# Layer norms by single chunks, without the matmuls nobody reads

### What does this kernel compute?

```python
x = layer_norm(ALPHA * x + 0.5 * mod[:, 0, 2] * y, ln_g[l, 0], ln_b[l, 0])
h = modulate(x, mod[:, 1, 0], mod[:, 1, 1])        # x * (1 + scale) + shift
proj = h @ mix_w_in[l]
...
def layer_norm(x, g, b):
    mu = jnp.mean(xf, axis=-1, keepdims=True)
    var = jnp.mean(jnp.square(xf - mu), axis=-1, keepdims=True)
    return (xf - mu) * lax.rsqrt(var + LN_EPS) * g + b
```

### Which lines change?

All groups become single chunks. In `apply`, VectorE splits the chunk two in front, then centres, then scales. `busy` is gone, the second totals close behind chunk 6 where it was chunk 3, the next part's last tile is taken behind chunk 5 where it was behind group 2, and ScalarE runs a Sqrt on one constant column ahead of the norm. The stores at the end go by single chunks.

```diff
-GROUPS = ((0, 1), (1, 2), (2, 4), (4, 6), (6, 8))
-GROUP_OF = (0, 1, 2, 2, 3, 3, 4, 4)
+GROUPS = tuple((k, k + 1) for k in range(DC))
-BUSY = (10, 8, 12, 6, 6)
...
@@ ScalarE, apply
+                eng.activation(eps_t[:, 3:4], eps_t[:, 0:1], ACT.Sqrt)
                 square_last(norm, 0)
                 mean_squared(norm, 0)
                 deviation(norm, 0)
...
@@ TensorE, after_norm
                         for k in range(DC):
-                            if k in [g[0] for g in GROUPS]:
-                                if n == 0 and not before_it:
-                                    busy(BUSY[GROUP_OF[k]])
-                                eng.wait_ge(s_nlo, len(GROUPS) * p.idx + GROUP_OF[k] + 1)
+                            eng.wait_ge(s_nlo, DC * p.idx + k + 1)
                             pair(0, p, k)
...
-                            if p in norm.parts and k == 3 and closing:
+                            if p in norm.parts and k == 6 and closing:
                                 close(norm, closing.pop(0))
...
@@ VectorE, scaled
-                if j and g < 2:
-                    centred(norm, j, g)
...
@@ VectorE, apply
                 for j, part in enumerate(parts):
-                    for g in range(len(GROUPS)):
+                    for g in range(DC):
+                        if g > 2 and norm.next:
+                            split_part(norm, part, g - 2)
+                        if j or g > 1:
+                            centred(norm, j, g)
+                        if g == 2 and norm.next:
+                            split_part(norm, part, 0)
                         scaled(norm, j, g)
-                        if 1 <= g < 4:
-                            centred(norm, j, g + 1)
-                        if norm.next and g:
-                            split_part(norm, part, g - 1)
-                        if g == 2 and j + 1 < len(parts):
+                        if g == 5 and j + 1 < len(parts):
                             last_tile(ln, j + 1)
                     if norm.next:
-                        split_part(norm, part, 4)
+                        split_part(norm, part, DC - 2)
+                        split_part(norm, part, DC - 1)
```

More of the change, by code:

```diff
@@ L329, in build @@
         aff_ctx = place("aff_ctx", [P, 2 * DC], F32, after("aff_lat"))
-        eps_t = place("eps_t", [P, 3], F32, after("aff_ctx"))
+        eps_t = place("eps_t", [P, 4], F32, after("aff_ctx"))
         nmax = place("nmax", [P, HEADS], F32, after("eps_t"))
@@ L1025, in _ @@
             for part in sched[-1][1].parts:
-                for g, (k0, k1) in enumerate(GROUPS):
+                for k0, k1 in GROUPS:
                     eng.wait_ge(s_fin, DC * (part.idx - sched[-1][1].parts[0].idx) + k1)
@@ L1029, in _ @@
                        .then_inc(s_out, 16)
-            eng.wait_ge(s_out, 16 * 2 * len(GROUPS))
+            eng.wait_ge(s_out, 16 * 2 * DC)
         @block.gpsimd
@@ L1099, in modulated @@
                                 continue
-                            eng.wait_ge(s_v, len(GROUPS) * part.nidx + GROUP_OF[k] + 1)
+                            eng.wait_ge(s_v, DC * part.nidx + k + 1)
                         eng.tensor_scalar(h32[:, k, part.cs], x[:, k, part.cs], g[:, k:k + 1], b[:, k:k + 1], ALU.mult,
@@ L2092, in pair @@
                                 mm.then_inc(s_tile, 1)
[L2094 to L2099, removed]
                     for n, p in enumerate(parts):
@@ L3166, in scaled @@
                 x, n = X[part.st][:, k0:k1, part.cs], k1 - k0
-                if j and g < 2:
-                    centred(norm, j, g)
                 eng.wait_ge(s_rstd, 2 * part.nidx + 2)
-                eng.wait_ge(s_u, len(GROUPS) * part.nidx + g + 1)
+                eng.wait_ge(s_u, DC * part.nidx + g + 1)
                 eng.tensor_tensor(x, x, rstd[part.st][:, part.cs].unsqueeze(1).broadcast_to([P, n, HALF]), ALU.mult)\
```

### What did one profiled run look like?

How to read it: one execution, slowest core, us unless ns; L and a number is a source line. 1 busy time by engine, 2 the same in 40 slices (tenths; PEclk the granted TensorE clock), 3 DMA queues, 4 the chain that set the end, 5 groups by cost and what they waited for, 6 DMA issues and landing times.

```text
span 3889.1 us, 49746 instructions
## 1 busy us (share of the span) xinstructions
PE 3761.7 (97%) x19930; PEld 3185.9 (82%) x19930; DVE 2337.0 (60%) x2937; ACT 1759.5 (45%) x2718; POOL 469.8 (12%) x499
## 2 busy tenths in 40 slices
PE   8999999999999999999998988999999999999998
PEld 6888877888888888788877778888888887888886
DVE  4555676644564667777435489675655457865335
ACT  2444434533453544446333178454453245854223
POOL 1000301200110011120013100140000231112001
PEclk7999999999999999999999999999999999999999
DMA  4554212344444432135322011213332112322221
GB/s 182 207 214 168 93 65 72 145 151 173 148 162 148 170 109 84 37 118 199 127 71 88 12 30 30 83 62 123 130 130 98 49 57 67 68 74 87 98 98 65
DMA packets 71653, 417.44 MB, mean 107 GB/s; under 512 B 8976, under 2 KB 12176, under 8 KB 30480
## 3 DMA queue, kind: packets, MB, share of 16 engines
q1 hardware_dynamic: 70176, 408.20, 29.9%
q10 hardware_dynamic: 1264, 6.29, 0.4%
HBM read 393.49 MB, written 2.10 MB: 102 GB/s over the span
## 4 chain that ended last, share of the span: by engine, by line
PE 85%; DVE 10%; ACT 3%; issue 1%; POOL 1%; DMA 0%; ACTq 0%; DVEq 0%; POOLq 0%
PE ps L2025 26%; PE ps L2026 25%; PE ps L2027 25%; DVE nmax L3808 2%; PE ps L2722 1%; DVE gp_lo L3825 1%; PE ps L2098 1%; DVE w_lo L2828 1%; DVE mp_lo L3825 1%; DVE gprob L3820 1%; PE ps L2253 1%; ACT w_hi L1309 1%; DVE mprob L3820 1%; PE ps L2462 1%; DVE rstd_lat L3148 0%
## 5 line engine op out<-in xcount | busy, mean ns | idle before, releaser
L2025 PE MATMUL ps<-h_hi,w_lo 128*128 128x512 f32 (+2 forms) x2872 | 1082.1, 377 | 31.7 <-DVE h_lo L3181 11.1
L2027 PE MATMUL ps<-h_hi,w_hi 128*128 128x512 f32 (+2 forms) x2872 | 1070.5, 373 | 0.0
L2026 PE MATMUL ps<-h_lo,w_hi 128*128 128x512 f32 (+1 forms) x2800 | 1044.3, 373 | 0.0
L2828 DVE TENSOR_TENSOR w_lo<-raw,w_hi 128x2048 fp32r<-128x2048 f32 (+3 forms) x253 | 537.1, 2123 | 652.0 <-ACT w_hi L1309 651.7
L1309 ACT ACTIVATE w_hi<-raw 128x2048 fp32r<-128x2048 f32 (+3 forms) x262 | 457.6, 1747 | 956.6 <-PE ps L2027 944.8
L2025 PEld LDWEIGHTS ps<-h_hi,w_lo 128*128 128x128 f32 (+1 forms) x2872 | 546.4, 190 | 132.6 <-issue 22.4
L2027 PEld LDWEIGHTS ps<-h_hi,w_hi 128*128 128x128 f32 (+1 forms) x2872 | 546.0, 190 | 96.1
L2026 PEld LDWEIGHTS ps<-h_lo,w_hi 128*128 128x128 f32 x2800 | 532.3, 190 | 89.1 <-issue 0.5
L2025 PE MATMUL ps<-hid_hi,w_lo 128*128 128x512 f32 (+1 forms) x1272 | 489.8, 385 | 16.8 <-DVE w_lo L2828 10.5
L2026 PE MATMUL ps<-hid_lo,w_hi 128*128 128x512 f32 (+1 forms) x1272 | 485.1, 381 | 0.0
L2027 PE MATMUL ps<-hid_hi,w_hi 128*128 128x512 f32 (+1 forms) x1272 | 484.8, 381 | 0.0
(11 more groups left out here) (495 smaller groups left out, 6058.7 us busy)
## 6 DMA issues: line engine op xcount, KB each, us to landing
raw<-ada SPq DMA_DIRECT2D x114, 1024.0 KB, 4.9
raw<-ffn_in SPq DMA_DIRECT2D x87, 1024.0 KB, 6.7
raw<-mlp_in SPq DMA_DIRECT2D x32, 1024.0 KB, 4.9
raw<-mlp_out SPq DMA_DIRECT2D x32, 1024.0 KB, 4.9
raw<-ffn_out SPq DMA_DIRECT2D x32, 768.0 KB, 4.4
raw<-ffn_out SPq DMA_DIRECT2D x32, 640.0 KB, 3.9
raw<-mix_p SPq DMA_DIRECT2D x14, 1024.0 KB, 4.8
raw<-mix_x SPq DMA_DIRECT2D x8, 1024.0 KB, 4.8
```

The costliest lines, as they stand in the source:

```text
L2025: eng.matmul(out, lo_w, hi_x, start=first, stop=False, skip_group_check=True)
L2026: eng.matmul(out, hi_w, lo_x, start=False, stop=False, skip_group_check=True)
L2027: return eng.matmul(out, hi_w, hi_x, start=False, stop=last, skip_group_check=True)
L2828: eng.tensor_tensor(w_lo[:, slot, 0:ln.width], raw[:, slot, 0:ln.width], w_hi[:, slot, 0:ln.width].bitcast(F32), ALU.subtract).then_inc(s_ ...
```

### How fast was the old version?

| | |
|---|---|
| median of 3 runs | 3888.85 us (3885.82 to 3891.77) |
| profiled execution, its own time | 3890.86 us |
| its span | 3889.1 us, mean granted clock 0.982 |
| TensorE busy | 3761.7 us (97%) |
| VectorE busy | 2337.0 us (60%) |
| ScalarE busy | 1759.5 us (45%) |
| chain that ended last | PE 85%, DVE 10%, ACT 3% |

### What did the forecast say?

TensorE was taken to bound the kernel nearly everywhere; a gain of 0.2 to 1 us a norm, 2 to 8 us over eight, against about 1 us lost at each of two norms, gave 3886 us, range 3875 to 3902.

### Faster or slower?

The edit hardly moved the run time (+0.36%).

The changed kernel took 3901.78 us (median of 13 runs, 3895.65 to 3911.07), the kernel before 3888.74 us beside it: ratio 1.0036, 95% interval 1.0027 to 1.0045. It is slower by 0.36%, about 14 us. The time lies just inside the range that was given (3875 to 3902), but it is slower than before, where the forecast of 3886 us was slightly faster.

What follows compares the result with a forecast made beforehand.

Steps and rivals of the forecast that it cites:

- TensorE bounds the kernel nearly everywhere and at a norm a serial chain decides: At the ten layer norms that feed or end a stage, a serial chain decides when the next matmuls may start.
- the matmuls without a reader, 5 us a norm: At eight norms, 42 unread matmuls each go, about 5.0 us a norm; some 2.6 us of TensorE's lead comes free.
- the early Sqrt gives 0.7 us a norm: An early dummy root takes a 1.28 us table load off the chain, an estimated 0.7 us a norm at seven norms.
- the second half's last split comes 2.5 us later, within 2.8 us of slack: At a norm's second token half, 2.5 us of an estimated 2.8 us of slack to TensorE is used.
- 0.2 to 1 us a norm: Gain kept at eight norms, 2 to 8 us in all, as TensorE's freed lead mostly ends in waiting.
- the second half itself: With single chunks, the second half's last split comes about 1.2 us later after its start.
- its start: Second totals close behind chunk 6 and the last tile moves back: the second half's chain starts an estimated 1.3 us later.
- a single chunk takes about 1.2 us: On VectorE, single chunks with a centring directly in front of its scaling make about 1.2 us a chunk.
- The strongest way to slower: Without fillers TensorE's clock falls at eight norms, about 2 us a norm, about 3903 us; slower in any way had 0.27.
- The norms without those matmuls, a loss of about 1 us each: The norm with the context ahead of it and the final one, without fillers, lose about 1 us each.

### Why the prediction failed

The kernel became 0.36% slower, about 14 us, because two parts of the change, the single chunks and the later closing of the second half's totals, stretch the chain of the second token half by more than TensorE had in hand. In the profiled executions the stretch from the first half's last tile to the first matmul on all 512 tokens (at the final norm: to the end) grew at every one of the ten norms: by 1.1 to 1.8 us at the six with two halves, by 2.1 us at the norm with the context ahead of it, by 3.1 and 1.0 us at the two with the context as a third part, and by 0.7 us at the final one. That is 15.5 us in all, enough for the whole loss. These two executions differ by only 10.7 us, since the changed kernel's came to its first such norm 5.6 us sooner; what made it so is not known. Ratios to the kernel before as it ran beside each, all without the matmuls that nobody reads and with the early Sqrt; "late totals" are second totals behind chunk 6:

| | second totals behind chunk 3 | behind chunk 6 |
|---|---|---|
| groups of one and two chunks | 0.9967 (0.9955 to 0.9979) | 1.0015 (1.0006 to 1.0024) |
| single chunks | 1.0008 (0.9999 to 1.0017) | 1.0036 (1.0027 to 1.0045) |

Single chunks cost 0.41% with early totals and 0.21% with late ones; late totals cost 0.48% and 0.28%. They are of about the same size and share a part; neither alone is the cause. Together they take 0.69%, about 27 us, and the rest of the change gives back 0.33%, about 13 us.

These ratios hold some falls of the clock. One norm of two halves, near 690 us, is free of them. There the same stretch, from last tile to first matmul on 512 tokens, is in the kernel before, then without the unread matmuls and with the early Sqrt, that with late totals, that with single chunks instead, and the changed kernel (length, busy and count of PE, PEld, DVE, ACT, POOL, granted clock, DMA share, GB/s):

```profile
690.91:726.19 35.28, 35.22 (x279) 34.52 (x278) 26.49 (x42) 20.62 (x35) 15.22 (x24) 1.00 0.25 90
...
686.44:720.25 33.81, 30.82 (x236) 29.39 (x235) 26.01 (x42) 19.82 (x36) 14.48 (x23) 1.00 0.26 94
...
683.91:720.06 36.15, 31.82 (x237) 29.68 (x235) 26.09 (x42) 19.98 (x36) 14.48 (x22) 1.00 0.24 88
...
687.14:723.18 36.04, 31.99 (x236) 29.64 (x235) 28.89 (x60) 20.39 (x36) 14.23 (x20) 1.00 0.24 88
...
688.18:725.30 37.12, 32.26 (x236) 29.82 (x235) 28.91 (x60) 20.62 (x36) 13.78 (x20) 1.00 0.23 86
```

With the clock at 1.00 in all five, taking out the matmuls and putting the Sqrt ahead gains 1.5 us; late totals alone cost 2.3, single chunks alone 2.2, both 3.3.

Point by point:

- **That TensorE bounds the kernel nearly everywhere and at a norm a serial chain decides.** Right. TensorE's waits for the splits of the 512 tokens rose from 11.1 to 36.3 us, and a wait of 9.2 us for the second unit's weights is new.
- **That the matmuls without a reader, 5 us a norm, cost less than their time.** Right. With all 336 taken out alone the kernel measured 3883.43 us, a ratio of 0.9983 (0.9972 to 0.9994), about 7 us. At a norm where the clock held, the stretch from last tile to first matmul on 512 tokens went from 35.69 to 34.66 us, so about 1 of the 5 us was time lost; at the four norms of two halves where it fell, in one execution, the stretch grew by 0.2 to 1.0 us. The fastest such execution took 3871.82 us, where 3882.51 was the fastest before.
- **That the early Sqrt gives 0.7 us a norm.** Right: 1.74 us from the deviation (VectorE's step in front of the root) to the reciprocal became 1.00. It did so at eight norms, where seven were forecast. Added to the kernel without those matmuls, it took the stretch at a norm without a fall of the clock from 34.66 to 33.90 us, and the kernel from 0.9983 to 0.9967. The intervals of these two overlap, and a part of the step is fewer clock falls (at one of six norms instead of four).
- **That the second half's last split comes 2.5 us later, within 2.8 us of slack, so that 0.2 to 1 us a norm is left as gain.** This is the step that failed: a term of the sum was too small. Against the last tile of the first half, the last split came 3.6 us later at the norm that the prediction was read from. Of the two pieces, the second half itself grew by 1.9 us (9.42 to 11.30), where 1.2 was forecast, and its start came 1.7 us later, where 1.3 was forecast. The early Sqrt had even pulled this start 0.7 us forward; from the first reciprocal to the second it was 2.4 us more (12.68 to 15.11), and the forecast does not say which of the two it meant. The slack itself was 2.6 us where 2.8 was estimated, so it was passed by 1.0 us, and TensorE came to the last chunk 1.0 us later than before where the forecast kept 0.2 to 1 us as gain.
- **What was overlooked in that term.** The forecast charged single chunks to the second half and the later start to the later totals. But single chunks lengthen the first half too, and it runs on the same VectorE ahead of the second: with single chunks and the totals closed behind chunk 3 as before, the second reciprocal came 14.3 us after the first, where groups of one and two chunks took 12.4. VectorE came to the second half's deviation at 1074.54, directly behind the first half's last split at 1074.19. Late totals alone took 14.7, both 15.1 to 15.5. Closing behind chunk 6 let the second mean square, the rounding of the second unit's weights and their split all start late, and TensorE, which had run ahead without the extra matmuls, met them with a wait of 1.54 us.
- **That a single chunk takes about 1.2 us.** Nearly right. Scaling waits for the centring directly in front of it and starts 0.52 us after it (1082.34 to 1082.86); the next, independent step starts 0.34 us later (1082.86 to 1083.20). With the split that is 0.52 + 0.34 + 0.34, or 1.2 us. Two chunks of the second half took 1.35 us, as their split had to wait for ScalarE. Before, two chunks in one group took 1.80 us from scaling to scaling (1085.78 to 1087.58), 0.90 a chunk. Of the 0.3 us between, an estimated 0.18 (0.52 less 0.34) comes from the new order of the steps and not from the smaller operations. Single chunks with the centring one chunk further ahead were not run, so how the cost divides is open. The wait for ScalarE's results behind the last chunk did not grow: 1.11 us before, 0.92 after.
- **The strongest way to slower: the clock falls at the eight norms, 3903 us.** The time is near that, but not by this way, so it is luck that the range still held it. In the changed kernel's profiled execution the granted clock was 1.00 at the six norms of two halves; at one of them TensorE was busy for 1.00 to 1.78 of 2 us in five windows in a row. At the two with the context as a third part it was 0.93 and 0.89 before and 0.90 and 0.93 after. Only at the norm with the context ahead was it lower after, 0.86 for 0.90, which may be a part of the 2.1 us there. With groups of one and two chunks and no extra matmuls it did fall, at four of the six in the execution without those matmuls alone: there the second reciprocal came 13.5 to 14.0 us after the first, without a fall 12.36. In the three such kernels it fell at four, one and five of the six norms, in the two with single chunks at none, in one profiled execution each. So single chunks may have bought an even flow to TensorE; the kernels with them were slower all the same.
- **The norms without those matmuls, a loss of about 1 us each.** At the final norm, from the first half's last tile to the end, 23.81 us became 24.55. At the norm with the context ahead of it the stretch from last tile to first matmul on 512 tokens grew by 2.1 us (35.03 to 37.14), more than forecast. The late totals did it: the second reciprocal came 20.46 us after the last tile before and 22.61 after, and with single chunks but early totals 20.46 again, with a stretch of 35.01 us.

The Trainium skill, in "VectorE: DVE Perf Modes", section "The TRN2 errata", says that VectorE's operations that read SBUF pay a fixed extra latency per instruction, and for an fp32 addition of two tensors gives (N+151)/0.96 ns, 691 ns at 512 elements; by this formula 256 elements take an estimated 424 ns. The trace agrees, with 0.42 us for a split of 256 elements and 0.68 for one of 512.

### What carries over to other kernels?

Here filler that hid a wait could be taken out with profit only while the chain behind the wait was not made longer in the same step: the kernel without filler and with the early table load alone took 3871.52 us, 0.33% less than before, and with the longer chain 0.36% more. Where two halves follow each other through the same engines, count what a finer grain adds to each half, let the first half's part run on into the second, up to the last consumer, and compare that sum with the slack read from the trace. A forecast that uses 2.5 of 2.8 us of slack has no margin for a term that is a third too small (2.5 forecast, 3.6 measured).

### What did the runs show of the hardware?

Whether the granted clock held differed between ways of handing TensorE the same work, and from norm to norm of one execution. With single chunks TensorE was busy for 7.4 of 10 us in the first half of a norm and the clock stayed at 1.00 (2.4 GHz). With groups of one and two chunks it was busy for 0.95 and 0.98 of 2 us in two windows in a row, and the clock fell to 0.50 (1.2 GHz); at another norm of that execution it was busy for 0.95 and 0.97, and the clock stayed at 1.00. So these rows do not say when it falls. The spread of the times does not either: the kernel without the unread matmuls ranged over 16 us, from 3871.82 to 3888.14 us, the kernel before over 10 beside it, and the changed kernel, whose clock held at these norms, over 15 (3895.65 to 3911.07).

On VectorE, operations of 0.41 to 0.43 us on 256 elements started 0.34 us apart where they were independent, and 0.52 us apart where one waited for the result of the one directly in front of it.
